# Leftover rows of a mixture of experts: another order of blocks, indices made in pieces, and a reordered start and end

## What was changed

- Start: the key, value and gate weights get semaphores of their own, value weights are issued after the first supertile is scaled, and two tables (`wsT`, `bs`) are loaded at the end of the key and value stage and not at the start.
- Attention: the first half of a query projection goes ahead of the second scores.
- Routing: six pairs of VectorE operations become three of twice the width.
- Experts: expert 0 takes no leftover block of another expert, so that ("O", 0) needs nothing of the second table; the blocks run as S0 O0 S1 S2 S3 S4 O1 O2 S5 O3 S6 ...; the second table is made between the first blocks, by one group of 32 matmuls; GpSimd issues the loads of expert 5 once O0 is done.
- Last stage: the final norm of a chunk, one VectorE operation, becomes a scaled copy on ScalarE and a multiplication on GpSimd.

```diff
--- before.py
+++ after.py
+            order = [("S", 0), ("O", 0), ("S", 1), ("S", 2), ("S", 3), ("S", 4), ("O", 1), ("O", 2)]
+            for i in range(5, NE + 2):
                 if i < NE:
                     order.append(("S", i))
-                if i >= 2:
-                    order.append(("O", i - 2))
+                order.append(("O", i - 2))
             place = {blk: n for n, blk in enumerate(order)}
...
-        N_CONST = 9
+        N_CONST = 7
...
@@ -663,15 +660,18 @@
                 ins.then_inc(out_ps, 1)
 
             pe.wait_ge(setup, N_SETUP)
-            pe.wait_ge(wkv_in, 48)
+            pe.wait_ge(wif_in, 16)
             gates(0)
             norm_bc(0)
             cums(0)
             gates_T(0)
             scales_bc(0)
+            pe.wait_ge(wkv_in, 16)
             for s in range(PS):
                 for i in range(8):
                     key_tile(s, i)
+                    if s == 0 and i == 0:
+                        pe.wait_ge(wkv_in, 32)
                     token_unit("v", s, i, v_ps)
                     if i == 0:
                         gates(s + 1)
...
@@ -874,10 +874,17 @@
 
             def table_part(b):
                 pe.wait_ge(oneh, b + 1)
-                pe.wait_ge(tab_v, 2 * b + 1 if b < 4 else b + 4)
+                pe.wait_ge(tab_v, 2 * b + 1)
                 for i in range(8):
                     ins = pe.matmul(table_bank(b), lhsT=loB[:, 8 * (b % 4) + i, :], rhs=hiA[b % 2][:, i, :], start=i == 0,
                                     stop=i == 7)
+                ins.then_inc(tab_ps, 1)
+
+            def table_rest():
+                pe.wait_ge(oneh, 8)
+                pe.wait_ge(ob_v, 3)
+                for i in range(32):
+                    ins = pe.matmul(table_bank(4), lhsT=loB[:, i, :], rhs=hiB[:, i // 8, i % 8, :], start=i == 0, stop=i == 31)
                 ins.then_inc(tab_ps, 1)
 
...
@@ -894,12 +901,12 @@
                     x_T(2 * u + 1)
                 if 0 <= w:
                     attn_out(2 * w)
+                if u < 8:
+                    if u == 0:
+                        pe.wait_ge(main_in, 160 + 80)
+                    query(u, 0)
                 if 0 <= v < 8:
                     scores(2 * v + 1)
-                if u < 8:
-                    if u == 0:
-                        pe.wait_ge(main_in, 128 + 80)
-                    query(u, 0)
                 if w >= 2 and w % 2 == 0:
                     counts(w // 2 - 1)
                 if 0 <= v < 8:
...
@@ -963,8 +970,8 @@
                 for half in range(2):
                     if n:
                         pe.wait_ge((ob_a, ob_v)[half], n)
-                    elif half:
-                        pe.wait_ge(tab_v, 12)
+                    if n == 3 and half:
+                        pe.wait_ge(tab_v, 9)
                     for fc in range(4):
                         ins = pe.matmul(banks[4 + half][:], lhsT=hgT[n % 2][:, fc, :], rhs=w[:, fc, half * 512:(half + 1) * 512],
                                         start=fc == 0, stop=fc == 3)
@@ -978,10 +985,9 @@
                     rows_T(n + 2)
                 if n + 1 < NBLK:
                     up(n + 1)
-                if n == 0:
-                    for b in range(4, 8):
-                        table_part(b)
                 down(n)
+                if n == 2:
+                    table_rest()
 
 
         def scalar_program():
...
@@ -1453,13 +1459,13 @@
                 s = stc[c % 3]
                 act.wait_ge(x2_rdy, 2 * NCH + 2 * c + 2)
                 table(AF.Ln)
-                if c >= 3:
-                    act.wait_ge(fnrm_v, c - 2)
                 act.activation(out=bjunk[:], in_=xf(c), func=AF.Square, accum_out=s[:, 0:1]).then_inc(nrm_a, 1)
-                act.wait_ge(nrm_a, 2 * NCH + 3 * c + 1)
+                act.wait_ge(nrm_a, 2 * NCH + 4 * c + 1)
                 act.activation(out=s[:, 1:2], in_=s[:, 0:1], func=AF.Ln, scale=1.0 / D, bias=epsc[:, 0:1]).then_inc(nrm_a, 1)
-                act.wait_ge(nrm_a, 2 * NCH + 3 * c + 2)
+                act.wait_ge(nrm_a, 2 * NCH + 4 * c + 2)
                 act.activation(out=s[:, 2:3], in_=s[:, 1:2], func=AF.Exp, scale=-0.5).then_inc(nrm_a, 1)
+                act.wait_ge(nrm_a, 2 * NCH + 4 * c + 3)
+                act.activation(out=xf(c), in_=xf(c), func=AF.Copy, scale=s[:, 2:3]).then_inc(nrm_a, 1)
 
 
...
@@ -1933,13 +1939,13 @@
                                                  op0=ALU.mult, op1=ALU.add)
                 rstep_(ins)
                 for k in range(2):
-                    rstep_(dve.scalar_tensor_tensor(out=flat(m01[k]), in0=flat(incl), scalar=float(k + 1), in1=flat(msk),
+                    rstep_(dve.scalar_tensor_tensor(out=m01[:, k, :, :].rearrange("p a b -> p (a b)"), in0=flat(incl), scalar=float(k + 1), in1=flat(msk),
                                                     op0=ALU.is_equal, op1=ALU.mult))
-                for k in range(2):
-                    for dst, src in ((pk, posb[:]), (ek, biota[:, 0:NE].unsqueeze(1).to_broadcast([128, 4, NE])),
-                                     (gate2, ml2[:])):
-                        rstep_(dve.tensor_tensor(out=tmpd[:], in0=m01[k][:], in1=src, op=ALU.mult))
-                        rstep_(dve.tensor_reduce(out=dst[:, cs, k], in_=tmpd[:], axis=AX.X, op=ALU.add))
+                for dst, src in ((pk, posb[:].unsqueeze(1)), (ek, biota[:, 0:NE].unsqueeze(1).unsqueeze(1)),
+                                 (gate2, ml2[:].unsqueeze(1))):
+                    rstep_(dve.tensor_tensor(out=tmpd[:], in0=m01[:], in1=src.to_broadcast([128, 2, 4, NE]), op=ALU.mult))
+                    rstep_(dve.tensor_reduce(out=dst[:, cs, :].rearrange("p a b -> p b a"), in_=tmpd[:], axis=AX.X,
+                                             op=ALU.add))
                 f8 = slice(8 * b, 8 * b + 8)
                 rstep_(dve.tensor_tensor(out=cmpt[:], in0=flat(pk)[:, f8].unsqueeze(2).to_broadcast([128, 8, 16]),
...
@@ -2029,14 +2035,29 @@
             route2(3)
...
             rstep_(dve.tensor_scalar(out=free[:], in0=own[:], scalar1=-1.0, scalar2=1.0, op0=ALU.mult, op1=ALU.add))
             rstep_(dve.tensor_tensor_scan(out=pendb[:], data0=ones32[:], data1=blocks[:], initial=0.0, op0=ALU.mult,
                                           op1=ALU.add))
@@ -2059,6 +2080,7 @@
             rstep_(dve.tensor_scalar(out=inv[:], in0=inv[:], scalar1=1.0e6, scalar2=pidx[:, 0:1], op0=ALU.mult, op1=ALU.add))
             rstep_(dve.tensor_tensor(out=ebf[:], in0=ebf[:], in1=inv[:], op=ALU.add))
             dve.tensor_copy(out=idxWi[:], in_=ebf[:]).then_inc(dest_rdy, 1)
+            hidden(0)
             lanes = biota[:, 0:NE].unsqueeze(1).to_broadcast([128, NE, NE])
             rstep_(dve.tensor_tensor(out=cmp2[:], in0=flat(ek).unsqueeze(2).to_broadcast([128, NE, NE]), in1=lanes,
                                      op=ALU.is_equal))
@@ -2074,30 +2096,17 @@
...
-                dve.wait_ge(silu_rdy, n + 1)
-                if n >= 2:
-                    dve.wait_ge(dn_ps, 2 * (n - 1))
-                dve.tensor_tensor(out=flat(hgT[n % 2]), in0=banks[2 * (n % 2) + 1][:], in1=slt[n % 2][:],
-                                  op=ALU.mult).then_inc(hg_rdy, 1)
-
-            def copy_down(n):
-                dve.wait_ge(dn_ps, 2 * n + 2)
-                if n >= NOB:
-                    dve.wait_ge(ob_st[n % NOB], 16 * (n // NOB))
-                dve.tensor_copy(out=ob[n % NOB][:, 512:1024], in_=banks[5][:]).then_inc(ob_v, 1)
-
-            hidden(0)
-            for n in range(NBLK):
+            hidden(2)
+            copy_down(1)
+            hidden(3)
+            copy_down(2)
+            add_table(4)
+            make_indices(NE + 1, NBLK)
+            for n in range(3, NBLK):
                 if n + 1 < NBLK:
                     hidden(n + 1)
                 copy_down(n)
...
@@ -2111,16 +2120,8 @@
                     dve.scalar_tensor_tensor(out=xf(c), in0=yf(k, c), scalar=gate2[:, c, k:k + 1],
                                              in1=xf(c), op0=ALU.mult, op1=ALU.add).then_inc(x2_rdy, 1)
 
-            def final_norm(c):
-                dve.wait_ge(nrm_a, 2 * NCH + 3 * (c + 1))
-                dve.scalar_tensor_tensor(out=xf(c), in0=xf(c), scalar=stc[c % 3][:, 2:3], in1=gf(), op0=ALU.mult,
-                                         op1=ALU.mult).then_inc(fnrm_v, 1)
-
-            for c in range(NCH + 1):
-                if c < NCH:
-                    add_rows(c)
-                if c:
-                    final_norm(c - 1)
+            for c in range(NCH):
+                add_rows(c)
 
 
         def gpsimd_program():
...
@@ -2189,14 +2190,16 @@
                 pool.tensor_tensor(out=dst[:, c, sl], in0=dst[:, c, sl], in1=tt[j % 3][:], op=ALU.mult).then_inc(gmul, 1)
 
 
-            pool.dma_start(out=Wif[:], in_=w_in_v[:, :, 4096:4104]).then_inc(wkv_in, 16)
+            pool.dma_start(out=Wif[:], in_=w_in_v[:, :, 4096:4104]).then_inc(wif_in, 16)
```

(125 more changed lines are left out.)

## What the kernel has to compute

```python
def hierarchical_moe(xn, w_rg, b_rg, w_re, b_re, w1, w3, w2):
    g_idx = jnp.argmax(g_logits, axis=-1)
    ...
    top_v, top_i = lax.top_k(e_in_group, MOE_TOPK)
    gate = p_g * jax.nn.softmax(top_v, axis=-1)
    ...
    def block_ffn(args):
        tok, e = args
        xb = xt[tok]
        hb = jax.nn.silu(xb @ w1[e]) * (xb @ w3[e])
        return hb @ w2[e]
    ...
    y = jnp.einsum('nk,nkd->nd', gate.astype(xt.dtype), y_assign)

x = x + hierarchical_moe(rmsnorm(x, norm_moe_g[l]), ...)
return rmsnorm(x, norm_f_g)
```

## Baseline

| What | Before |
|---|---|
| time, median of 3 runs | 2551.04 us (2546.06 to 2556.18) |
| profiled execution: time, span | 2550.28 us, 2549.2 us |
| spans of the 8 cores | 2517.7 to 2549.2 us |
| TensorE busy | 1773.5 us (70%) |
| VectorE busy | 1217.3 us (48%) |
| ScalarE busy | 1086.0 us (43%) |
| GpSimd busy | 886.6 us (35%) |
| DMA of the key weights, issue to landing | 26.3 us |
| DMA of the value weights, issue to landing | 43.3 us |
| one expert's w1, w3, w2 in the stage, issue to landing | 13.3, 19.5, 24.8 us |
| GpSimd tensor_tensor, 128x1024 float32, mean | 2409 ns |
| VectorE routing, one 128x128 float32 op of `route2` | 0.29 us |

### Profiler output for the unedited kernel

How to read it: one execution, slowest core, us unless ns; L and a number is a source line. 1 busy time by engine, 2 the same in 40 slices (tenths; PEclk the granted TensorE clock), 3 DMA queues, 4 the chain that set the end, 5 groups by cost and what they waited for, 6 DMA issues and landing times.

```text
span 2549.2 us, 43960 instructions; the slowest of 8 cores (2517.7 to 2549.2 us)
## 1 busy us (share of the span) xinstructions
PE 1773.5 (70%) x13168; PEld 1108.0 (43%) x13368; DVE 1217.3 (48%) x2494; ACT 1086.0 (43%) x1955; POOL 886.6 (35%) x1001
## 2 busy tenths in 40 slices
PE   0798888988887987978974786742666666556640
PEld 0354444544443443444432555532555555445530
DVE  0567666656657567477461466665111111111118
ACT  1577767656654554545542544510212221112214
POOL 3434434433242541640533323010434443444320
PEclk9899999989999999999986887875878888788875
DMA  8577676877422622523418532127599999999959
GB/s 176 136 149 149 150 172 142 158 152 225 158 103 80 228 99 96 190 96 116 149 63 252 155 112 71 50 76 137 110 180 177 185 186 189 192 192 182 205 173 342
DMA packets 142981, 391.99 MB, mean 154 GB/s; under 512 B 34458, under 2 KB 65562, under 8 KB 120480
## 3 DMA queue, kind: packets, MB, share of 16 engines
q0 software_dynamic: 72144, 160.55, 36.9%
q1 hardware_dynamic: 56784, 186.67, 21.8%
q10 hardware_dynamic: 13824, 41.95, 4.8%
HBM read 680.56 MB, written 87.03 MB: 301 GB/s over the span
## 4 chain that ended last, share of the span: by engine, by line
PE 31%; DMA 26%; DVE 16%; issue 13%; POOL 7%; ACT 4%; DVEq 1%; SPq 1%; ACTq 0%; POOLq 0%
PE bank L556 9%; DMA s_wring_<-w2r 8%; PE bank L536 6%; DMA s_wring<-w2r 6%; DVE s_cacc L1612 5%; PE bank L955 4%; DMA s_xTs<-xT_seq 4%; PE bank L662 2%; DMA s_yin<-x1s 2%; PE bank L836 2%; DMA s_rowS<-xn3d,s_row_i 1%; PE bank L969 1%; DVE s_Cm L1630 1%; PE bank L780 1%; POOL s_xTb L2159 1%
## 5 line engine op out<-in xcount | busy, mean ns | idle before, releaser
L1612 DVE SCALAR_TENSOR_TENSOR s_cacc<-s_pre,s_convw,s_cacc 128x512 f32<-128x512 f32 x480 | 369.6, 770 | 34.8 <-DVE s_cacc L1612 1.4
L556 PE MATMUL bank<-s_wsb,s_xTb 128*128 128x512 bf16 x1491 | 353.3, 384 | 35.0 <-DMA s_wsb<-wst 8.5
L2090 DVE TENSOR_TENSOR s_hgT<-bank,s_silu 128x512 bf16<-128x512 f32 x64 | 44.2, 692 | 530.6 <-PE bank L955 530.6
L2159 POOL TENSOR_SCALAR s_xTb<-s_xTs,s_gmix 128x512 bf16<-128x512 f32 x128 | 211.0, 1649 | 152.9 <-DMA s_xTs<-xT_seq 148.5
L955 PE MATMUL bank<-s_xbT,s_wring_ 128*128 128x128 bf16 x2304 | 165.8, 244 | 121.0 <-DMA s_wring_<-w2r 121.0
L556 PEld LDWEIGHTS bank<-s_wsb,s_xTb 128*128 128x128 bf16 x1536 | 146.5, 99 | 196.4 <-issue 49.1
L955 PE MATMUL bank<-s_xbT,s_wring 128*128 128x128 bf16 x1792 | 138.4, 253 | 121.8 <-DMA s_wring<-w2r 96.3
L955 PEld LDWEIGHTS bank<-s_xbT,s_wring_ 128*128 128x128 bf16 x2304 | 161.1, 111 | 123.2 <-issue 123.2
L1058 ACT ACTIVATE s_cacc<-s_pre,s_convb,s_convw 128x512 f32<-128x512 f32 x160 | 129.6, 810 | 169.0 <-DVE s_pre L1602 168.6
L536 PE MATMUL bank<-s_xTb,s_Wk 128*128 128x512 bf16 x736 | 190.7, 400 | 5.2 <-ACT s_mnT L1198 2.7
L556 PE MATMUL bank<-s_Wv,s_xTb 128*128 128x512 bf16 x746 | 183.9, 386 | 7.4 <-DVE s_pre L1602 5.7
(11 more groups left out here) (314 smaller groups left out, 3329.9 us busy)
## 6 DMA issues: line engine op xcount, KB each, us to landing
s_wsb<-wst SPq DMA_DIRECT2D x74, 1024.0 KB, 5.2
s_xt<-xseq ACTq DMA_DIRECT2D x64, 512.0 KB, 5.8
s_xTs<-xT_seq SPq DMA_DIRECT2D x128, 256.0 KB, 5.1
s_wring_<-w1r POOLq DMA_DIRECT2D x18, 1024.0 KB, 13.3
s_wring_<-w3r POOLq DMA_DIRECT2D x18, 1024.0 KB, 19.5
s_wring_<-w2r POOLq DMA_DIRECT2D x18, 1024.0 KB, 24.8
wst<-w_in POOLq DMA_DIRECT2D x16, 1024.0 KB, 15.8
s_wring<-yk SPq DMA_DIRECT2D x32, 512.0 KB, 12.9
```

The lines of the kernel that those rows point to most:

```text
L556: ins = pe.matmul(bk[:], lhsT=xin(s)[:, kc, c * 128:(c + 1) * 128], rhs=w[:, kc, off:off + 512], start=kc == 0, stop=kc == 7)
L1612: dve.scalar_tensor_tensor(out=cacc[n % 4][:], in0=pre[n % 4][:, j:j + 512], scalar=convw[:, ci, j:j + 1], in1=cacc[n % 4][:], op0=ALU.mul ...
L2159: pool.tensor_scalar(out=xin(s)[:, kc, :], in0=xTs[n % 2][:], scalar1=gmix[:, kc:kc + 1], scalar2=None, op0=ALU.mult).then_inc(xTb_rdy, 1)
```

## Expected

Stages follow each other, so savings add: start 8, routing 5, experts 10 (paced by transfers, only idle DMA winnable), last stage 4, together 27 us, giving 2524 us. Range 2508 to 2543; faster 0.82, within 0.5% 0.12, slower 0.06.

## Timing with the edit

Change in run time: +1.7%.

The kernel became slower: 2594.51 us (median of 4 runs, 2580.24 to 2603.10) against 2548.55 us (4 runs of the kernel before on the same chip). The ratio is 1.017, with a 95% interval of 1.0118 to 1.0222.

What follows compares the result with a forecast made beforehand.

Steps and rivals of the forecast that it cites:

- moving a query half moves nothing much: Attention: putting a query half ahead of the second scores was given almost no effect on the time.
- Last stage: forecast 4 us less: Final norm off VectorE: 10 us over 16 chunks, less 2.3 for the tail and less for nearly full DMA: 4 us.
- its case for a slower kernel: Block order starves the ring and GpSimd's multiplications slow VectorE's adds: 2566 us; chance of slower 0.06.
- the other danger named there: Experts: O1 waits for late indices and replaced weights behind expert 5's loads in one queue; part of the 2566 us case.
- The second half of the term: Last stage: loads already fill most of the DMA, so the saving shrinks to 4 us.
- Start: forecast 8 us less: Start: wsT gone and value weights held back; values then wait for their 2 MB; 8 us taken as kept.
- over 10: Start: keys can begin over 10 us earlier with wsT gone and value weights held back.
- Experts: forecast 10 us less: Experts: only idle DMA can be won, in two early holes of 20 us each; 10 us counted of 40.
- expert 5 loads some 40 us earlier: Experts: O0 no longer waits for the second table or replaced weights, so these loads go some 40 us earlier.
- Routing: forecast 5 us less: Routing: six VectorE operations fewer per call at 0.29 us and a gap, against three wider; four calls, some 5 us.

## Looking back

### Why the prediction was wrong

The forecast was 2524 us, 27 us faster; the kernel became 1.7% slower, 2594.5 against 2548.6 us.

**The main cause is the order of the query projection and the second scores on TensorE.** The step that failed is this one: the prediction put the move at nothing, with "moving a query half moves nothing much" and no reason. With this order alone undone, the attention stage went from 368.7 to 330.8 us; with this order alone put into the kernel before, that kernel became 1.24% slower (interval 0.86 to 1.61%) and the stage went from 338.8 to 371.8 us. With the last stage undone in both, the new order took 36.0 us more than the old one in the mean of cores and executions (2571.1 against 2535.1 us). The query half needs a copy of the transposed rows, which ScalarE makes only after the exponentials of the first scores. Before, the second scores went out as soon as those exponentials had emptied the bank, and the query half filled the time in which VectorE and ScalarE worked on them. After, TensorE stands still until the copy is made (33.8 us in all on core 4), then does the query half, and only then the second scores; VectorE scales the first probabilities behind the second maximum, so these come late too (wait 36.6 us against 14.3). Of the 29.9 us by which the stage grew, TensorE's idle time is 17.5 us; in the other 12.4 us the same matmuls take longer, such as those of the output projection, 478 against 415 ns each on core 4, where they now come behind a wait and in one round had a granted clock of 0.67 and not 1.00. With the copy moved ahead of the exponentials the stage fell to 345.3 us, 23 of 38 us. Most of the remaining 14.5 us goes with the wait for the scaled probabilities, which stayed at 34.4 us on core 4 (9.0 us with the old order): the query half that used to cover it now lies ahead of it. That last step is argued from the waits and was not isolated. The step was judged by the amount of work, which is the same, and not by what each piece waits for and what it covers.

**Last stage: forecast 4 us less, measured 11.2 us more.** The change moved a multiplication of the final norm from VectorE to GpSimd, and the term took the durations of operations as they are when they run alone. GpSimd's multiplication (2.34 us at its shortest) and VectorE's adds (1.28 us, two inputs from SBUF) hold each other up: the adds went from a mean of 1282 to 2165 ns, 18 of them at 1.27 to 1.29 us and 14 at 3.18 to 3.37 us. With the multiplication left out they were 1283 ns. With the last stage alone put back, it took 68.9 us. The term's own sum is off too: 3.95 us of VectorE less 3.1 us of ScalarE is 13.6 us over 16 chunks, where the prediction has 10. The forecast named this as a danger, in its case for a slower kernel, and counted nothing for it in the sum; the other danger named there, that the new block order starves the ring of weights, did not come (experts below). The Trainium skill, SBUF — State Buffer, section "SBUF: two separate sides", says that VectorE with two SBUF inputs and a GpSimd operation that reads SBUF share a port pair which one of them holds for its whole instruction. By that rule a chunk needs 2 x 1.28 + 2.34 = 4.90 us (an estimate from the rows), and the trace nearly agrees, with 4.63 us and with adds of two lengths only. The second half of the term, that the loads leave little to win, was right: without the multiplication the stage was still 67.0 us, with VectorE waiting 30.8 us for loads.

**Start: forecast 8 us less, measured 0 after the second supertile.** Keys did begin 12 us earlier (52.6 against 64.5 us), as forecast by "over 10". But the value weights' 2 MB were only moved from ahead of the keys to behind them, through the same DMA engines. TensorE waited 9.9 us for them, activations then waited 12.0 us beside them, and the second supertile's gates began at 77.5 us against 76.5. How much was kept was the mis-sized part.

**Experts: forecast 10 us less, measured 0** (706.2 against 706.0 us; 709 to 715 us in the experiments with the new block order and 712 us in the one with the old, beside all of which the kernel before took 0.7% longer too). That expert 5 loads some 40 us earlier was right: 45 us. But O1, the block ("O", 1), now is the seventh block, its rows wait for the second table, and the weights of expert 6 wait for O1: they were issued 86.4 us after the first gathered rows, before 79.9. The idle stretch of the DMA moved and did not close (shares of 0.02 and 0.14, before 0.01 and 0.12), and from there on the stage goes at the pace of its transfers as before.

**Routing: forecast 5 us less, measured 6 to 8.** Three pairs of operations of 0.42 to 0.43 us each replace six pairs of 0.29 us; from the first multiplication to the comparison that follows it is 3.16 us and not 4.72, so four calls save 6.2 us. With the old order of scores and query the attention stage is 331 to 333 us against 338.8. This term came out; no run has the wider operations alone, so that the stage's gain is theirs is argued from these lengths.

Sum of the measured pieces: start and key stages -2, attention +30 (order +38, routing -8), experts 0, last stage +11, so +39 us in the mean of the cores, as found (2534.7 to 2574.1).

### What to carry to other kernels

Ask of every moved instruction what it waits for on the other engines' queues, and what wait it used to cover; the amount of work says nothing about either. A transfer that only changes places within a stretch where the DMA is full gives its gain back at its next reader, and an idle stretch closes only if the transfers that follow can go out earlier too, not just the first. A wait in front of matmuls can cost more than its own length, as they may then take longer. Before VectorE's work on SBUF operands is handed to GpSimd, add the two times as if the engines took turns, and look at the transfers behind them.

### What the hardware showed

The contention of GpSimd and VectorE shows in the trace as longer instructions, not as idle time: in the last stage VectorE was busy 68.1 us with 32 adds that took 40.4 to 40.9 us without GpSimd's work. So the busy column rises while the engine gets nothing more done, and only the durations against those of the kernel before give it away: 18 adds of 1.27 to 1.29 us and 14 of 3.18 to 3.37 us, so an add is either as short as before or longer by most of a multiplication, and none is somewhat slower. GpSimd's own operation had a mean of 2725 ns here and 2.34 us at its shortest.

The same matmuls took longer where TensorE came to them from a wait: in one round 16 of the output projection took 5.30 us with a granted clock of 0.67, and 3.62 us with the old order of scores and query put back, where it was 1.00.
